# The first loads of an eight-core attention block: x's first two tiles in one transfer, the first weight unit in one piece

## The diff under test

x's tiles 0 and 1 come in one transfer and land side by side in `gx_x0`; unit 0 comes in one transfer of 512 KB on the ring's own semaphore. The number of input transfers goes down by two. The order of issue becomes: x 0 and 1, unit 0, unit 1, x 2 and 3, unit 2, x 4 and 5, unit 3, x 6 and 7, then the four constants, unit 4 and on. ScalarE and VectorE still split unit 0 in halves, and both now wait for tile 1 of x before (ScalarE) or beside (VectorE) their first halves. In the same edit nearly all slot tables are renumbered; the diff shows those of the first 25 us and some others, without their continued lines.

```diff
--- before.py
+++ after.py
@@ -57,7 +57,7 @@
...
-X_LOADS = ((0,), (1,), (2, 3), (4, 5), (6, 7))
+X_LOADS = ((0, 1), (2, 3), (4, 5), (6, 7))
...
-KEYS_AT = {38: 0, 45: 1}
...
-HALO_AT, R_AT = 50, 59
...
-HI_AT = {1: 1, 3: 2, 5: 3, 7: 4, 8: 5, 9: 6, 10: 7, 13: 8, 15: 9, 17: 10, 19: 11, 20: 12, 21: 13, 24: 14, 25: 15, 29: 16,
...
-X_STATS_AT = {12: 0, 14: 1, 15: 2}
...
-X_HI_AT = {0: 0, 1: 1, 2: 2, 3: 3, 4: 4, 5: 5, 6: 6, 7: 7}
-FIRST_HI_AT = {0: 0, 1: 1}
...
-ACT_SLOTS = 72
...
-NORM_AT = {16: (KV, 0), 19: (KV, 1), 23: (Q0, 0), 24: (Q0, 1), 27: (Q1, 0), 33: (Q1, 1), 54: (MEM, 0), 55: (MEM, 1)}
...
+KEYS_AT = {39: 0, 46: 1}
...
+HALO_AT, R_AT = 50, 64
...
+HI_AT = {2: 1, 4: 2, 6: 3, 8: 4, 9: 5, 10: 6, 11: 7, 13: 8, 14: 9, 16: 10, 17: 11, 18: 12, 21: 13, 28: 14, 29: 15,
...
+X_STATS_AT = {12: 0, 13: 1, 15: 2}
...
+X_HI_AT = {0: 0, 1: 1, 3: 2, 4: 3, 5: 4, 6: 5, 7: 6, 8: 7}
+FIRST_HI_AT = {1: 0, 2: 1}
...
+ACT_SLOTS = 68
...
+NORM_AT = {15: (KV, 0), 17: (KV, 1), 22: (Q0, 0), 23: (Q0, 1), 24: (Q1, 0), 33: (Q1, 1), 55: (MEM, 0), 56: (MEM, 1)}
...
-X_LO_AT = {0: 0, 2: 1, 3: 2, 4: 3, 5: 4, 6: 5, 7: 6, 8: 7}
...
+X_LO_AT = {0: 0, 1: 1, 2: 2, 3: 3, 4: 4, 5: 5, 6: 6, 7: 7}
 FIRST_LO_AT = {0: 0, 1: 1}
-BIAS_AT = {6: 2, 12: 1, 21: 0}
-X_VAR_AT, HALO_X_VAR_AT, MEM_X_VAR_AT, HALO_SUM_AT = 14, 16, 42, 12
...
-DVE_SLOTS = 78
+BIAS_AT = {6: 2, 7: 1, 10: 0}
+X_VAR_AT, HALO_X_VAR_AT, MEM_X_VAR_AT, HALO_SUM_AT = 11, 14, 36, 10
...
+DVE_SLOTS = 79
...
 
         const_full = sem("const_full")
         xT_full = [sem(f"xT_full{i}") for i in range(len(X_LOADS))]
-        first_full = [sem(f"first_full{i}") for i in range(2)]
         raw_full = [sem(f"raw_full{i}") for i in range(RAW_RING)]
         tok_full = [sem(f"tok_full{i}") for i in range(5)]
         memT_full = [sem(f"memT_full{i}") for i in range(4)]
@@ -331,7 +330,10 @@
 
         def x_land(k, cols):
 
-            return gx_x0[:, 2 * KT + cols.start:2 * KT + cols.stop] if k == 0 else x_raw[:, k, cols]
+            if k >= len(X_LOADS[0]):
+                return x_raw[:, k, cols]
+            first = 2 * KT + k * (TOK + HALO)
+            return gx_x0[:, first + cols.start:first + cols.stop]
 
         def x_part(k, part, cols):
 
@@ -388,7 +390,7 @@
 
         def wait_raw(eng, j):
 
-            eng.wait_ge(raw_full[j % RAW_RING], 16 * (j // RAW_RING + (j % RAW_RING > 0)))
+            eng.wait_ge(raw_full[j % RAW_RING], 16 * (j // RAW_RING + 1))
 
         def wait_unit_over(eng, j):
 
@@ -429,27 +431,21 @@
                     sp.dma_start(x_raw[:, ks[0]:ks[-1] + 1, :].rearrange("p k n -> p (k n)"),
                                  xT[:, first:end]).then_inc(xT_full[i], 16)
 
-            def load_half(i):
-                cols = slice(i * 512, (i + 1) * 512)
-                sp.dma_start(raw[:, 0, cols], w[ORDER[0], :, cols]).then_inc(first_full[i], 16)
-
             def load_unit(j):
                 if j >= RAW_RING:
                     wait_lo(sp, j - RAW_RING)
                 sp.dma_start(raw[:, j % RAW_RING, :], w[ORDER[j]]).then_inc(raw_full[j % RAW_RING], 16)
 
             load_x(0)
-            load_half(0)
+            load_unit(0)
+            load_unit(1)
             load_x(1)
-            load_half(1)
-            load_unit(1)
+            load_unit(2)
             load_x(2)
-            load_unit(2)
+            load_unit(3)
             load_x(3)
             for dst, src in ((slope_dist[:], alibi), (ident[:], ident_d), (gn[:], gains), (snk[:], sink)):
                 sp.dma_start(dst, src).then_inc(const_full, 16)
-            load_unit(3)
-            load_x(4)
             load_unit(4)
             load_unit(5)
             load_unit(6)
@@ -608,7 +604,7 @@
                 if q in FIRST_HI_AT:
                     half_unit = FIRST_HI_AT[q]
                     cols = slice(half_unit * 512, (half_unit + 1) * 512)
-                    act.wait_ge(first_full[half_unit], 16)
+                    wait_raw(act, 0)
                     act.activation(ws[:, 0, 0, cols], raw[:, 0, cols], ACT.Copy).then_inc(w_hi, 1)
                 if q in HI_AT:
                     unit_hi(HI_AT[q])

```

More of the change, by code:

```diff
@@ L65 @@
 PV_UNITS = [u for u in range(N_UNITS) if u < WIN_UNITS or (u - WIN_UNITS) % TILES == TILES - 1]
-QK_AT = {55: 0, 58: 1, 62: 2, 67: 3, 72: 4, 76: 5, 82: 6, 90: 7, 103: 8, 105: 9, 111: 10, 116: 11}
-T_AT = {65: 0, 67: 1, 74: 2, 84: 3, 90: 4, 94: 5, 98: 6, 110: 7, 114: 8, 117: 9, 122: 10, 124: 11}
-PV_AT = {72: 0, 81: 1, 86: 2, 91: 3, 97: 4, 103: 5, 104: 6, 113: 7, 123: 9, 127: 11}
-KEYS_AT = {38: 0, 45: 1}
-Q_AT = {51: (0, 0), 53: (0, 1), 69: (1, 0), 71: (1, 1)}
-MK_AT = {100: 0, 101: 1}
-HALO_AT, R_AT = 50, 59
@@ L76 @@
-Y_HALF_AT = {42: 0, 44: 1, 47: 2, 50: 3, 53: 4, 58: 5, 62: 6, 64: 7, 68: 9, 70: 11}
-P_HI_AT = {33: 0, 34: 1, 41: 2, 46: 3, 49: 4, 52: 5, 54: 6, 62: 7, 64: 8, 65: 9, 67: 10, 68: 11}
-EXP_AT = {26: 0, 30: 1, 35: 2, 40: 3, 43: 4, 45: 5, 51: 6, 54: 7, 61: 8, 63: 9, 64: 10, 66: 11}
-HI_AT = {1: 1, 3: 2, 5: 3, 7: 4, 8: 5, 9: 6, 10: 7, 13: 8, 15: 9, 17: 10, 19: 11, 20: 12, 21: 13, 24: 14, 25: 15, 29: 16,
-         31: 17, 32: 18, 34: 19, 38: 20, 39: 21, 44: 22, 45: 23, 46: 24, 47: 25, 48: 26, 53: 27, 56: 28, 57: 29, 60: 30,
-         63: 31, 64: 32, 65: 33, 66: 34, 71: 35}
@@ L92 @@
-FIRST_HI_AT = {0: 0, 1: 1}
-HALO_SQUARE_AT, VALUES_AT, HALO_VALUES_AT, MEM_VALUES_AT = 13, 15, 20, 50
-ACT_SLOTS = 72
[L96 to L106, removed]
@@ L107 @@
-NORM_AT = {16: (KV, 0), 19: (KV, 1), 23: (Q0, 0), 24: (Q0, 1), 27: (Q1, 0), 33: (Q1, 1), 54: (MEM, 0), 55: (MEM, 1)}
-KEYS_LO_AT = {20: 0, 22: 1}
+QK_AT = {56: 0, 60: 1, 64: 2, 69: 3, 75: 4, 78: 5, 84: 6, 88: 7, 103: 8, 106: 9, 110: 10, 115: 11}
+T_AT = {67: 0, 68: 1, 78: 2, 83: 3, 88: 4, 92: 5, 96: 6, 110: 7, 115: 8, 116: 9, 117: 10, 123: 11}
+PV_AT = {76: 0, 82: 1, 86: 2, 91: 3, 94: 4, 102: 5, 106: 6, 114: 7, 120: 9, 126: 11}
+KEYS_AT = {39: 0, 46: 1}
+Q_AT = {52: (0, 0), 54: (0, 1), 70: (1, 0), 73: (1, 1)}
@@ new lines @@
+MK_AT = {98: 0, 99: 1}
+HALO_AT, R_AT = 50, 64
+Y_HALF_AT = {41: 0, 45: 1, 48: 2, 49: 3, 50: 4, 56: 5, 58: 6, 60: 7, 65: 9, 67: 11}
+P_HI_AT = {36: 0, 38: 1, 42: 2, 46: 3, 47: 4, 49: 5, 51: 6, 58: 7, 61: 8, 62: 9, 64: 10, 66: 11}
+EXP_AT = {33: 0, 34: 1, 37: 2, 40: 3, 41: 4, 46: 5, 48: 6, 55: 7, 56: 8, 57: 9, 59: 10, 63: 11}
+HI_AT = {2: 1, 4: 2, 6: 3, 8: 4, 9: 5, 10: 6, 11: 7, 13: 8, 14: 9, 16: 10, 17: 11, 18: 12, 21: 13, 28: 14, 29: 15,
+         31: 16, 32: 17, 34: 18, 35: 19, 39: 20, 40: 21, 43: 22, 44: 23, 46: 24, 49: 25, 50: 26, 51: 27, 53: 28, 54: 29,
+         56: 30, 58: 31, 61: 32, 64: 33, 65: 34, 66: 35}
@@ new lines @@
+X_STATS_AT = {12: 0, 13: 1, 15: 2}
+MEM_STATS_AT = {30: 3, 35: 4}
+MEM_HI_AT = {19: 0, 20: 1, 24: 2, 25: 3, 26: 4, 27: 5, 30: 6, 36: 7}
+SQUARE_AT = {10: (KV, 0), 11: (KV, 1), 14: (Q0, 0), 16: (Q0, 1), 22: (Q1, 0), 23: (Q1, 1), 41: (MEM, 0), 45: (MEM, 1)}
+KEYS_HI_AT = {17: 0, 21: 1}
+Q_EVAC_AT = {28: (0, 0), 29: (0, 1), 38: (1, 0), 39: (1, 1)}
+MK_HI_AT = {51: 0, 52: 1}
+TANH_AT = {38: 0, 42: 1, 59: 2, 60: 3, 64: 4}
+Y_HI_AT = {51: 0, 53: 1, 62: 2, 66: 3, 67: 4}
+X_HI_AT = {0: 0, 1: 1, 3: 2, 4: 3, 5: 4, 6: 5, 7: 6, 8: 7}
@@ new lines @@
+FIRST_HI_AT = {1: 0, 2: 1}
+HALO_SQUARE_AT, VALUES_AT, HALO_VALUES_AT, MEM_VALUES_AT = 15, 15, 18, 45
+ACT_SLOTS = 68
+Z_AT = {36: 0, 42: 1, 58: 2, 61: 3, 63: 4}
+SCORE_AT = {26: 0, 30: 1, 35: 2, 38: 3, 42: 4, 45: 5, 49: 6, 54: 7, 62: 8, 65: 9, 67: 10, 71: 11}
+Y_ADD_AT = {45: 0, 48: 1, 53: 2, 55: 3, 57: 4, 64: 5, 68: 6, 70: 7, 74: 9, 76: 11}
+P_LO_AT = {37: 0, 38: 1, 45: 2, 50: 3, 53: 4, 55: 5, 58: 6, 68: 7, 70: 8, 71: 9, 73: 10, 74: 11}
+RECIP_AT = {32: 0, 34: 1, 40: 2, 44: 3, 46: 4, 52: 5, 54: 6, 63: 7, 65: 8, 67: 9, 69: 10, 72: 11}
@@ new lines @@
+LO_AT = {1: 1, 2: 2, 5: 3, 6: 4, 7: 5, 8: 6, 9: 7, 11: 8, 13: 9, 16: 10, 18: 11, 19: 12, 24: 14, 25: 15, 29: 16, 32: 17,
+         36: 18, 40: 19, 41: 20, 43: 21, 47: 22, 50: 23, 51: 24, 58: 25, 60: 26, 61: 27, 66: 28, 68: 29, 71: 30, 72: 31,
+         74: 32, 76: 33, 77: 34, 78: 35}
+MEM_LO_AT = {21: 0, 26: 1, 27: 2, 28: 3, 30: 4, 31: 5, 38: 6, 39: 7}
+SUMS_AT = {8: (KV, 0), 12: (KV, 1), 13: (Q0, 0), 17: (Q0, 1), 22: (Q1, 0), 23: (Q1, 1), 45: (MEM, 0), 49: (MEM, 1)}
+VARIANCE_AT = {11: (KV, 0), 12: (KV, 1), 16: (Q0, 0), 18: (Q0, 1), 23: (Q1, 0), 24: (Q1, 1), 49: (MEM, 0), 50: (MEM, 1)}
@@ L109 @@
+NORM_AT = {15: (KV, 0), 17: (KV, 1), 22: (Q0, 0), 23: (Q0, 1), 24: (Q1, 0), 33: (Q1, 1), 55: (MEM, 0), 56: (MEM, 1)}
+KEYS_LO_AT = {18: 0, 21: 1}
 MK_LO_AT = {58: 0, 59: 1}
-SILU_AT = {41: 0, 43: 1, 63: 2, 71: 3, 73: 4}
-Y_LO_AT = {60: 0, 64: 1, 68: 2, 72: 3, 76: 4}
-X_LO_AT = {0: 0, 2: 1, 3: 2, 4: 3, 5: 4, 6: 5, 7: 6, 8: 7}
+SILU_AT = {42: 0, 46: 1, 69: 2, 73: 3, 75: 4}
+Y_LO_AT = {58: 0, 65: 1, 71: 2, 74: 3, 77: 4}
+X_LO_AT = {0: 0, 1: 1, 2: 2, 3: 3, 4: 4, 5: 5, 6: 6, 7: 7}
 FIRST_LO_AT = {0: 0, 1: 1}
-BIAS_AT = {6: 2, 12: 1, 21: 0}
@@ L115 @@
-X_VAR_AT, HALO_X_VAR_AT, MEM_X_VAR_AT, HALO_SUM_AT = 14, 16, 42, 12
-HALO_VARIANCE_AT, HALO_NORM_AT, V_EVEN_AT, HALO_KEYS_AT = 16, 21, 36, 23
```

(13 more changed lines are left out.)

## The program it belongs to

```python
D_MODEL, SEQ, CHUNK, HEAD_DIM, N_HEADS = 1024, 2048, 64, 64, 16
A_KV_HEADS, A_WINDOW_CHUNKS, MEM_HEADS, N_MEM = 2, 2, 4, 256

def rms_norm(x, g):
    xf = x.astype(jnp.float32)
    y = xf * lax.rsqrt(jnp.mean(xf * xf, axis=-1, keepdims=True) + EPS)
    return (y * g.astype(jnp.float32)).astype(x.dtype)

def sliding_window_sink_attention(u, qn_g, kn_g, sink):
    B, S, _ = u.shape
    NC = S // CHUNK
    G = N_HEADS // A_KV_HEADS
    W = A_WINDOW_CHUNKS
    f32 = jnp.float32
    q, k, v = jnp.split(u, [N_HEADS * HEAD_DIM, N_HEADS * HEAD_DIM + A_KV_HEADS * HEAD_DIM], axis=-1)
    q = rms_norm(q.reshape(B, S, N_HEADS, HEAD_DIM), qn_g).astype(f32).reshape(B, NC, CHUNK, A_KV_HEADS, G, HEAD_DIM)
    k = rms_norm(k.reshape(B, S, A_KV_HEADS, HEAD_DIM), kn_g).astype(f32).reshape(B, NC, CHUNK, A_KV_HEADS, HEAD_DIM)
    v = v.astype(f32).reshape(B, NC, CHUNK, A_KV_HEADS, HEAD_DIM)
    pad = ((0, 0), (W - 1, 0), (0, 0), (0, 0), (0, 0))
    kp = jnp.pad(k, pad)
    vp = jnp.pad(v, pad)
    kb = jnp.concatenate([kp[:, o:o + NC] for o in range(W)], axis=2)
    vb = jnp.concatenate([vp[:, o:o + NC] for o in range(W)], axis=2)
    logits = jnp.einsum('bnqkgd,bnskd->bnkgqs', q, kb) * HEAD_DIM ** -0.5
    i = jnp.arange(CHUNK)[:, None]
    j = jnp.arange(W * CHUNK)[None, :]
    dist = jnp.abs(i - j + (W - 1) * CHUNK).astype(f32)
    slopes = alibi_slopes(N_HEADS).reshape(A_KV_HEADS, G)
    logits = logits - slopes[:, :, None, None] * dist
    key_chunk = jnp.arange(NC)[:, None] - (W - 1) + jnp.arange(W * CHUNK)[None, :] // CHUNK
    valid = key_chunk >= 0
    logits = jnp.where(valid[None, :, None, None, None, :], logits, NEG)
    sink_f = sink.astype(f32).reshape(A_KV_HEADS, G)[None, None, :, :, None, None]
    m = jnp.maximum(jnp.max(logits, axis=-1, keepdims=True), sink_f)
    p = jnp.exp(logits - m)
    p = p / (jnp.sum(p, axis=-1, keepdims=True) + jnp.exp(sink_f - m))
    out = jnp.einsum('bnkgqs,bnskd->bnqkgd', p, vb)
    return out.reshape(B, S, MIX_WIDTH)

def memory_cross_attention(uq, qn_g, mem_k, mem_v):
    B, S, _ = uq.shape
    q = rms_norm(uq.reshape(B, S, MEM_HEADS, HEAD_DIM), qn_g).astype(jnp.float32)
    logits = jnp.einsum('bshd,bmhd->bhsm', q, mem_k) * HEAD_DIM ** -0.5
    p = jax.nn.softmax(logits, axis=-1)
    return jnp.einsum('bhsm,bmhd->bshd', p, mem_v).reshape(B, S, MEM_WIDTH)

def reference(x, mem, ...):
    mk, mv = jnp.split(rms_norm(mem, mem_norm_g) @ mem_w_kv, 2, axis=-1)
    mk = rms_norm(mk.reshape(B, -1, MEM_HEADS, HEAD_DIM), mem_k_norm_g).astype(jnp.float32)
    mv = mv.reshape(B, -1, MEM_HEADS, HEAD_DIM).astype(jnp.float32)
    u = rms_norm(x, norm_g[0]) @ a_w_in[0]
    u_mix, u_memq, u_gate = jnp.split(u, [A_IN, A_IN + MEM_WIDTH], axis=-1)
    y_mix = sliding_window_sink_attention(u_mix, ...)
    y_mem = memory_cross_attention(u_memq, mem_q_norm_g[0], mk, mv)
    y = jnp.concatenate([y_mix, y_mem], axis=-1) * jax.nn.silu(u_gate)
    return x + y @ w_out[0]
```

## Where the time went without the edit

| what | before |
|---|---|
| time, median of 3 runs (lowest to highest) | 143.17 us (143.11 to 143.3) |
| time of the profiled execution | 142.8 us |
| its span, slowest core (all cores) | 140.4 us (138.3 to 140.4) |
| TensorE matmuls busy (share of span) | 131.7 us (94%) |
| VectorE busy | 115.2 us (82%) |
| ScalarE busy | 98.1 us (70%) |
| GpSimd busy | 42.0 us (30%) |
| read from memory / written | 23.87 MB / 1.05 MB |

### Its profile

The page is one execution under the profiler, slowest core; times in us unless marked ns, Lnnn a source line. Parts: engine busy times, 40 slices in busy tenths (PEclk is TensorE's granted clock), DMA queues, the critical chain, the costliest instruction groups (busy, mean ns, idle before and its releaser), DMA issues.

```text
span 140.3 us, 2345 instructions; the slowest of 8 cores (138.3 to 140.4 us)
## 1 busy us (share of the span) xinstructions
PE 131.7 (94%) x786; PEld 112.4 (80%) x786; DVE 115.2 (82%) x265; ACT 98.1 (70%) x212; POOL 42.0 (30%) x39
## 2 busy tenths in 40 slices
PE   5859969999999899999999999999999899999992
PEld 6738648888887798987877899899988688888881
DVE  0336978767999999987979989999999988799653
ACT  4456286948997686989799899579994889462200
POOL 2000000005844744160020572956204083610000
PEclk9999999999999999999999999999999999999999
DMA  4899999999999844440493266450314443100034
GB/s 102 193 325 282 305 348 329 313 280 355 364 346 322 245 165 155 149 149 5 149 242 116 93 183 193 183 195 0 95 60 149 149 140 107 51 5 0 0 125 174
DMA packets 8586, 25.06 MB, mean 179 GB/s; under 512 B 1216, under 2 KB 1984, under 8 KB 8576
## 3 DMA queue, kind: packets, MB, share of 16 engines
q1 hardware_dynamic: 8576, 24.93, 55.5%
HBM read 23.87 MB, written 1.05 MB: 178 GB/s over the span
## 4 chain that ended last, share of the span: by engine, by line
PE 52%; DVE 19%; DMA 15%; SPq 5%; issue 4%; ACT 3%; DVEq 0%; ACTq 0%
PE acc L1156 17%; PE acc L1138 11%; DMA u_norm<-in_halo 8%; PE acc L1123 8%; DMA raw<-in_w 7%; DVE w_split L708 6%; PE turn L1011 5%; PE sc L995 4%; PE acc L1182 3%; SPq L450 2%; PE turn L1022 2%; DVE mq L918 1%; PE turn L1032 1%; DVE x_tok L973 1%; ACT w_split L548 1%
## 5 line engine op out<-in xcount | busy, mean ns | idle before, releaser
L708 DVE TENSOR_TENSOR w_split<-raw,w_split 128x1024 fp32r<-128x1024 f32 x34 | 42.9, 1268 | 6.4 <-ACT w_split L548 6.4
L548 ACT ACTIVATE w_split<-raw 128x1024 fp32r<-128x1024 f32 x35 | 36.6, 1053 | 8.3 <-DMA raw<-in_w 8.2
L1156 PE MATMUL acc<-xn,w_split 128*128 128x256 f32 x240 | 33.4, 288 | 0.0
L1156 PEld LDWEIGHTS acc<-xn,w_split 128*128 128x128 f32 x240 | 30.5, 191 | 1.2
L519 POOL TENSOR_TENSOR p_score<-p_score,rinv 128x512 f32<-128x512 f32 x12 | 18.3, 1531 | 35.9 <-DVE rinv L804 35.8
L1111 PE MATMUL acc<-w_split,xn 128*128 128x512 f32 x96 | 24.5, 399 | 3.5 <-ACT w_split L612 1.6
L1138 PE MATMUL acc<-w_split,y_split 128*128 128x512 f32 x96 | 24.5, 397 | 0.0
L1111 PEld LDWEIGHTS acc<-w_split,xn 128*128 128x128 f32 x96 | 17.1, 188 | 8.4 <-ACT w_split L612 2.0
L1138 PEld LDWEIGHTS acc<-w_split,y_split 128*128 128x128 f32 x96 | 17.3, 188 | 3.2
L603 ACT ACTIVATE p_score<-p_score,nmax 128x129 f32<-128x129 f32 (+1 forms) x40 | 16.4, 414 | 1.4 <-DVE nmax L775 1.4
L509 POOL TENSOR_TENSOR ur<-uvar,half 128x8 f32<-128x8 f32 (+1 forms) x8 | 12.8, 1604 | 7.8 <-DVE uvar L861 7.8
(11 more groups left out here) (108 smaller groups left out, 194.3 us busy)
## 6 DMA issues: line engine op xcount, KB each, us to landing
raw<-in_w SPq DMA_DIRECT2D x35, 512.0 KB, 4.9
x_tok<-in_x SPq DMA_DIRECT2D x2, 512.0 KB, 11.7
y<-in_memT SPq DMA_DIRECT2D x4, 256.0 KB, 12.5
gate<-in_mem SPq DMA_DIRECT2D x2, 512.0 KB, 9.1
gate<-in_xT SPq DMA_DIRECT2D x3, 320.0 KB, 9.5
out<-x_tok SPq DMA_DIRECT2D x3, 256.0 KB, 2.4
raw<-in_w SPq DMA_DIRECT2D x2, 256.0 KB, 4.6
u_norm<-in_halo SPq DMA_DIRECT2D x1, 256.0 KB, 11.8
```

The source lines that it names most:

```text
L548: act.activation(ws[:, j % W_RING, 0, :], raw[:, j % RAW_RING, :], ACT.Copy).then_inc(w_hi, 1)
L708: dve.tensor_tensor(ws[:, j % W_RING, 1, :], raw[:, j % RAW_RING, :], ws[:, j % W_RING, 0, :].bitcast(F32), ALU.subtract).then_inc(w_lo, 1)
L1156: last = pe.matmul(bank[:, j * TOK:(j + 1) * TOK], weights(n, b, slice(first_col + j * P, first_col + (j + 1) * P)), x_part(k, a, slice(0, ...
```

## A guess before measuring

TensorE, bound by transfers at the start and nearly always busy after 12 us, was to gain 1.0 us through the loads, with moved slots at zero: 143.2 - 1.0 = 142.2 us, range 141.1 to 143.3 us.

## On the chip

Slower: a run takes 1.8% more time than it did.

The changed kernel takes 145.68 us (145.21 to 146.07, 4 runs) against 143.24 us before (4 runs): a ratio of 1.0185, 95% interval 1.0138 to 1.0232. Its profiled execution took 145.21 us, with a span of 143.0 us on the slowest core, core 1; the eight cores span 139.7 to 143.0 us. On the chip of the first four experiments some cores had a mean granted clock near 0.83 in most executions, so for those four the spans of the cores above 0.95 are compared, and the time is that of an execution without such cores.

The account below looks back on a forecast made before the run.

Parts of the forecast that it names:

- The moved slots I put at zero on balance, with an uncertainty of half a microsecond.: Whole kernel: the renumbered slots were put at zero on balance, with an uncertainty of half a microsecond.
- The strongest way to the other side: Middle: renumbered slots make VectorE's norms and low parts late, ending at 143.8 us; chance of slower by over 0.2%: 0.18.
- ScalarE starts at about 6.2 and TensorE at 6.9 us.: Start: 426,000 bytes at 246 GB/s take 1.7 us, so both engines start 1.7 us later than before.
- Two steps take about 1.6 us each, so unit 0 ends near 10.2 us, 1.1 us sooner.: Start: matmuls without waits take about 1.6 us per two steps, ending unit 0 near 10.2 us instead of 11.27.
- What the change gives or takes at the start is passed on only if the loads behind keep pace.: After the first 12 us: TensorE is busy nearly without a break, so the loads decide whether the start's change carries through.
- The chain should come forward by about 1 us too: Halo's transfer, landing at 34.46 us amid full DMA engines: the chain running through it comes about 1 us earlier.
- The transfer time saved is about 1.2 us.: Loads from 5 to 10 us: raising 246 GB/s to 323 saves about 1.2 us of the 5 us.

Follow-up runs that it names:

- the first four experiments: Changed kernel with v_even's copy in slot 36 (no time); new loads, old tables (142.76 us); changed kernel with GpSimd's subtraction on VectorE (143.66), with nine matmuls behind the wait (148.06).

## Review

### Why the prediction was wrong

The forecast was 142.2 us, 1.0 us faster; the kernel takes 145.68 us, 2.4 us slower than the 143.24 us of the kernel before.

**The main cause** is the order that the renumbered slot tables give ScalarE at 43 us. It writes the high part of weight unit 13 ahead of the second tile's keys, so that GpSimd's 2.65 us subtraction starts 2.3 us earlier (44.2 instead of 46.5 us) and falls on a stretch in which VectorE copies and combines operands in SBUF. The next such instruction of VectorE is held until GpSimd is through (2.63 us for a copy of 0.41 us), the halo's norm and the keys' low parts behind it come late, TensorE stands idle for 2.2 us, and on six of eight cores its granted clock then drops from 1.00 to 0.50 for 3.4 us. With unit 13's high part moved by one slot, behind the keys, and all else of the change kept, the kernel took 142.83 us against 143.46: the ratio to the kernel before, each time on the same chip, goes from 1.0185 to 0.9964 (95% interval 0.9928 to 1.0000), so the whole loss hangs on this one collision. With GpSimd's subtraction given to VectorE instead, the copy was back at 0.41 us and the wait at 0.24 us too. Counted on each core from the point just ahead of the halo's transpose to the end, the kernel before takes 94.3 to 95.0 us, the one with the entry moved 93.9 to 94.2, and the changed kernel 96.0 to 96.3 on the two cores whose clock stayed up and 97.0 to 97.6 on the other six: an estimate of some 2 us for the hold and 1.1 us for the clock.

**"The moved slots I put at zero on balance, with an uncertainty of half a microsecond."** This is the step that failed; it left out 3.2 us (1.0185 - 0.9964 = 2.2% of 143). The tables were treated as noise round a change of loads, when they were its larger part: with the new loads under the old tables one run took 142.76 us, against 143.43 to 143.94 before. The full diff, in lines that are not among those printed, moves the copy of `v_even` from slot 36 to 19, ahead of the halo's norm in slot 20, and the keys behind unit 13; neither was followed up.

**The strongest way to the other side** was named as VectorE reaching its norms late in the middle, at 143.8 us. VectorE was late there, but the time was 145.7 us: what made it late was the hold by GpSimd, and neither that nor the clock was in the forecast.

**"ScalarE starts at about 6.2 and TensorE at 6.9 us."** Measured are 6.96 and 7.64: unit 0 came 0.75 us later than the rate of 246 GB/s gave.

**"Two steps take about 1.6 us each, so unit 0 ends near 10.2 us, 1.1 us sooner."** It ended at 13.56 us, 2.3 us later than before. The matmuls took 0.42 to 0.49 us each instead of 0.26, after an idleness of 2.5 us behind the warm-up matmuls. The prediction had put the 2.28 us of the first six in the kernel before down to waits, but here the low parts were written by 8.31 us, before the fifth matmul, and six still took 2.93 us. On three cores it is in part the clock, whose mean is 0.83 from 4 to 14 us. The other five show 1.00 there, and on four of them, the core of these numbers included, six matmuls took 2.92 or 2.93 us all the same (1.66 us on the fifth), so the cause stays open. The error had no effect on the time, as the next point says.

**"What the change gives or takes at the start is passed on only if the loads behind keep pace."** The gain of 1.1 us did not exist, and the loss of 2.3 us was not passed on either: it was 1.44 us at 34 us and gone at 45.9 us, since the kernel before has waits of TensorE of its own in that stretch: it took 13.34 us from 32.58 to 45.92 us, with its weight loads idle for 0.53, 0.94 and 0.56 us in between, and the kernel after took 11.83 us from 34.02 us without them, for the same work. With the loads alone changed, TensorE waited 2.1 to 3.1 us for unit 0 on all cores, was 0.8 us late at that point by the medians of the cores, and the medians of the spans differed by 0.4 us. A start that is mostly hidden was judged as one that is bound.

**"The chain should come forward by about 1 us too"**, by the landing of the halo's transfer at 34.46 us. In the changed kernel it landed at 21.95 + 11.1 = 33.05 us, but ScalarE read it at 34.62 us, where before it had been 34.49: the new table puts a square ahead that waits for TensorE for 1.56 us. The earlier landing is not clear of noise either: the median of the eight cores is 33.4 us before and 32.5 in the changed kernel, but 34.2 in the profile with the one entry moved, which has the same loads.

**"The transfer time saved is about 1.2 us."** From 5 to 15 us the two kernels move the same, 246 and 323 GB/s against 287 and 274 GB/s in the windows from 5 to 10 and 10 to 15 us. So longer rows brought no gain in bytes that these windows show.

The Trainium skill, page "GPSIMD Engine Reference", section "Key points", says that GpSimd shares its interfaces to SBUF, the on-chip memory of the operands, with VectorE, with contention for VectorE instructions in a 2-port performance mode or with two SBUF inputs. The trace agrees on both kinds: the copy went from 0.41 to 2.63 us, and the scalar_tensor_tensor with two SBUF inputs from 0.35 to 2.38. The page "VectorE: DVE Perf Modes", section "The perf-mode tier table", puts an fp32 copy within SBUF at the doubled rate and a tensor_tensor at the single one; the trace agrees, with 0.41 us for 512 elements copied and 0.69 us for 512 subtracted.

### What to carry to other kernels

When a change renumbers the slots of several engines, follow each engine's order through the stretch where the engine that bounds the kernel last waits; the named part of a change may be the smaller one. GpSimd work on large SBUF operands is better placed beside VectorE work that reads TensorE's banks (PSUM) than beside copies and two-operand work in SBUF: here one slot was worth 3.2 us. A late start is worth repairing only if the trace shows that the engines meet no common wait behind it.

### What the runs showed of the hardware beyond that

A wait of TensorE can cost clock as well as time. After some 2.2 us of idleness in a kernel that is busy otherwise, the granted clock fell from 2.4 to 1.2 GHz for about 3.4 us on six of eight cores and on two not at all, with waits as long. After a wait of 1.5 us (the copy put back) it stayed up on all six cores that could be compared, and with the 2.2 us filled with nine useless matmuls it stayed up on all eight. The Trainium skill, page "TensorE: Matmul & The Clock Gate", section "What's actually happening", ties the gate to how busy TensorE has been lately; these rows agree. The fall cost 1.1 us a core, counted from just ahead of the wait to the end (97.0 to 97.6 us where it fell, 96.0 to 96.3 where it did not), and not the 1.7 us by which 3.4 us at half clock are longer; where the rest is hidden was not tried.

The hold seems to work both ways: GpSimd's subtraction took 2.65 us where it began at 44.21 us with a two-operand subtraction of VectorE running until 44.60, and 2.39 to 2.40 us on all cores with the one entry moved. It let VectorE's reductions and its instructions with an operand in PSUM pass at their usual 0.69 us. Not every GpSimd instruction holds for its whole length in the profile: beside one on 128x8 elements, from 42.41 to 44.05 us, VectorE's two-operand subtraction at 43.37 us took its usual 1.23 us.
